# State of the other half's tokens from summed x·K products, multiplied with V's weights once

### Which function is being tuned?

```python
h = rmsnorm(x, g_mix)
z = h @ w_in                     # columns: retention q 512, k 512, v 1024, gate 1024, ...
rq, rk = rotate(rq), rotate(rk) * 128 ** -0.5
# per head, chunk by chunk (C = 128, N = 32 chunks, lg = log(1 - 2 ** (-5 - head)))
k_decay = exp(lg * (C - 1 - idx)); chunk_decay = exp(lg * C)
inner = ((rq @ rk.T) * causal_decay) @ rv
kv    = (rk * k_decay).T @ rv                 # 128 x 256 a head and chunk
state = state * chunk_decay + kv              # carried from chunk to chunk
cross = (rq * q_decay) @ state_before_chunk
y     = rmsnorm(inner + cross) ; ret_branch = (silu(rg) * y) @ w_ret_out
...                                           # dilated attention, merge gates, MLP, gated add
```

### What was edited?

For the other half the state is computed as (sum over tiles of x^T · decayed K)^T · Wv. Each K tile gets the whole decay up to the end of the other half (16 more sets of 4 columns in `rtab`, applied by ScalarE in four multiplications instead of one by GpSimd). Six of the eight 128-row blocks of the 1024 x 512 sum are added up in six PSUM banks over the 16 tiles (`g`); the last two follow from the kept rows and K tiles when two banks are free (`g2`). The sum is copied to `GT` in SBUF (`g_cp`), multiplied with V's weights (`state`), and copied to `R32` (`st_cp`). All 16 row tiles and K tiles are kept, in SBUF that is free until the own tiles. The transposes use one PSUM bank instead of two. The loads are issued in another order: K, Q, V, gate instead of K, V, Q, gate. Own tiles compute what they did.

```diff
@@ -61,35 +61,42 @@
 
 
 STEP_R = 14.0
+STEP_R0 = 27.7
+STEP_G = 3.9
 
 
 def seq_ret():
 
 
     b = {}
-    at = -(NT + 2) * 6.3 - NT * STEP_R
+    at = -(NT + 2) * STEP_G - (NT - 1) * STEP_R - STEP_R0
     for T in range(-2, NT2 + 3):
         b[T] = at
-        at += 6.3 if T < NT else STEP_R if T < NT2 else 10.0
+        at += STEP_G if T < NT else STEP_R0 if T == NT else STEP_R if T < NT2 else 10.0
     ev = []
     for T in range(NT2):
         n = b[T - 2]
-        h = b[T - 1] + (1.75 if T - 1 < NT else 7.8)
+        h = b[T - 1] + (1.75 if T - 1 < NT else 4.4 if T - 1 == NT else 7.8)
         late = T - 2 >= NT
         ev += [(n + (3.0 if late else 0.5), "x_sq", T), (n + (9.3 if late else 1.7), "x_rs", T),
-               (n + (10.4 if late else 3.3), "x_sc", T), (h, "x_tr", T), (h + 0.6, "x_cp", T), (n - 6.0, "x_in", T), (n - 5.9, "r_tab", T)]
+               (n + (10.4 if late else 3.3), "x_sc", T), (h, "x_tr", T), (h + 0.6, "x_cp", T), (n - 9.0, "x_in", T), (n - 8.9, "r_tab", T)]
         s, e = b[T], b[T + 1]
-        if T < NT2 - 1:
-            ev += [(s + (4.6 if T < NT else 5.9), "kd", T)]
         if T < NT:
-            ev += [(s, "k", T), (s + 2.3, "v0", T), (s + 4.05, "v1", T), (s + 4.1, "v_cp", T), (s + 1.8, "k_rope", T),
-                   (s + 3.3, "kf", T)]
+            ev += [(s, "k", T), (s + 1.8, "k_rope", T), (s + 3.3, "kf", T), (e + (3.45 if T < NT - 1 else 1.4), "kd", T),
+                   (e + STEP_G + (2.4 if T < NT - 2 else 1.75) if T < NT - 1 else e + 3.05, "g", T)]
         else:
             f, g = b[T + 1], b[T + 2]
-            ev += [(s, "k", T), (s + 2.0, "q", T), (s + 3.75, "v0", T), (s + 5.75, "v1", T), (s + 8.3, "g0", T), (s + 10.6, "g1", T),
-                   (s + 12.3, "qk_tr", T), (s + 1.8, "k_rope", T), (s + 4.1, "q_rope", T), (s + 4.6, "kf", T),
-                   (s + 7.0, "qf", T), (s + 5.6, "v_cp", T), (s + 10.1, "silu0", T), (s + 12.3, "silu1", T), (s + 12.5, "gn", T),
-                   (s + 13.0, "qk_cp", T)]
+
+            q, y = (10.2, 13.7) if T == NT else (0.0, 0.0)
+            if T == NT:
+                ev += [(s + 4.35, "g_cp", 0), (s + 5.0, "g_cp", 1), (s + 4.9, "g2", 0), (s + 11.9, "g_cp", 2), (s + 17.1, "state", 0),
+                       (s + 20.6, "st_cp", 0), (s + 21.2, "rbf", NT)]
+            if T < NT2 - 1:
+                ev += [(s + 5.9 + q, "kd", T)]
+            ev += [(s, "k", T), (s + 2.0 + q, "q", T), (s + 3.75 + q, "v0", T), (s + 5.75 + q, "v1", T), (s + 8.3 + y, "g0", T),
+                   (s + 10.6 + y, "g1", T), (s + 12.3 + y, "qk_tr", T), (s + 1.8, "k_rope", T), (s + 4.1 + q, "q_rope", T),
+                   (s + 4.6, "kf", T), (s + 7.0 + q, "qf", T), (s + 5.6 + q, "v_cp", T), (s + 10.1 + y, "silu0", T),
+                   (s + 12.3 + y, "silu1", T), (s + 12.5 + y, "gn", T), (s + 13.0 + y, "qk_cp", T)]
             if T < NT2 - 1:
                 ev += [(f + 7.5, "s", T), (f + 8.6, "mt", T), (f + 12.8, "o", T)]
             else:
...
@@ -249,6 +252,21 @@
 
     before = [U for U in range(T) if x_slot(U) == x_slot(T)]
     return before[-1] if before else None
+
+
+def xn_of(k, T):
+
+    return k.xnG[T] if T < NT else k.xn[T % 3]
+
+
+def state_count(T):
+
+    return 4 * (T - NT + 2)
+
+
+
+def g_bank(k, c):
+    return (k.pz[1], k.pz[2], k.ps[0], k.ps[1], k.po[0], k.po[1], k.po[0], k.po[1])[c]
 
 
 def x_count(T):
...
@@ -375,12 +393,21 @@
         self.MT = tile("MT", [128, 512], F32)
         self.rP = tile("rP", [128, 512], BF16)
         self.v = ring("v", [128, 1024], BF16, 3)
+        gt_at = self.at
         self.Rbf = ring("Rbf", [128, 1024], BF16, 2)
         self.qkT = ring("qkT", [128, 1024], BF16, 2)
         self.sgl = ring("sgl", [128, 1024], BF16, 3)
         self.rb = tile("rb", [128, 1024], BF16)
-        self.rt = tile("rt", [128, 12], F32)
+        self.rt = tile("rt", [128, 12 + 4 * NT], F32)
         self.t4 = {k: ring("r4" + k, [128, 4], F32, 2) for k in ("ss", "t", "sd", "rr", "rstd")}
+
+        self.at = gt_at
+        self.GT = tile("GT", [128, 8, 512], BF16)
+
+        self.at = act_at
+        self.kdG = ring("kdG", [128, 512], BF16, NT)
+        self.at = own_at
+        self.xnG = ring("xnG", [128, D], BF16, NT - 2) + self.sgl[1:3]
 
         self.at = act_at + 16384
         self.xt = ring("xt", [128, D], F32, 4)
...
@@ -684,11 +715,33 @@
         T, t = i, i - NT
         if what == "x_tr":
             pe.wait_ge(k.n_xn, T + 1)
-            if (what, T) in PT_BEFORE:
+            if T >= 1:
                 pe.wait_ge(*pt_copied(k, PT_BEFORE[(what, T)]))
-            elif T >= 3:
-                pe.wait_ge(k.n_hT, T - 1)
-            transposes(k.ptb[T % 2 if T <= NT else 0], k.xn[T % 3][:], 8).then_inc(k.n_tr, 1)
+            transposes(k.ptb[0], xn_of(k, T)[:], 8).then_inc(k.n_tr, 1)
+        if what == "g":
+
+            pe.wait_ge(k.r_kdG, T + 1)
+            for c in range(6):
+                ins = pe.matmul(g_bank(k, c)[:], k.xnG[T][:, c * 128:(c + 1) * 128], k.kdG[T][:], start=(T == 0), stop=(T == NT - 1))
+            if T == NT - 1:
+                ins.then_inc(k.r_g, 1)
+        if what == "g2":
+
+            for c in (6, 7):
+                pe.wait_ge((k.r_gc_act, k.r_gc_dve)[c % 2], 1)
+                for U in range(NT):
+                    ins = pe.matmul(g_bank(k, c)[:], k.xnG[U][:, c * 128:(c + 1) * 128], k.kdG[U][:], start=(U == 0), stop=(U == NT - 1))
+                ins.then_inc(k.r_g, 1)
+        if what == "state":
+
+            pe.wait_ge(k.r_gc_act, 4)
+            pe.wait_ge(k.r_gc_dve, 4)
+            for h in range(4):
+                for c in range(8):
+                    ins = pe.matmul(k.po[h // 2][:, h % 2 * 256:(h % 2 + 1) * 256], k.GT[:, c, h * 128:(h + 1) * 128],
+                                    (k.Wv0, k.Wv1)[h // 2][:, c, h % 2 * 256:(h % 2 + 1) * 256], start=(c == 0), stop=(c == 7))
+                if h % 2 == 1:
+                    ins.then_inc(k.r_st, 1)
         if what == "k":
             if T == 0:
                 pe.wait_ge(k.w_rk, 16)
@@ -699,15 +752,17 @@
         if what == "q":
             if t == 0:
                 pe.wait_ge(k.w_rq, 16)
+                pe.wait_ge(k.r_gc_act, 2)
             else:
                 pe.wait_ge(k.r_qB, t)
             proj(BQ, T, k.Wq).then_inc(k.r_bq, 1)
         if what in ("v0", "v1"):
             hf = int(what == "v1")
-            if T == 0:
+            if t == 0:
                 pe.wait_ge(k.w_rv[hf], 16)
+                pe.wait_ge(*((k.r_gc_dve, 2), (k.r_gc_act, 3))[hf])
             else:
-                pe.wait_ge(k.r_vc, 2 * (T - 1) + hf + 1)
+                pe.wait_ge(k.r_vc, 2 * (t - 1) + hf + 1)
             if t >= 1:
                 pe.wait_ge(k.r_sil, 2 * (t - 1) + hf + 1)
             proj((BV0, BV1)[hf], T, (k.Wv0, k.Wv1)[hf]).then_inc(k.r_bv, 1)
...
@@ -992,15 +1040,30 @@
             else:
                 dst = k.hT_own[:, :, t * 128:(t + 1) * 128]
             act.wait_ge(k.n_tr, T + 1)
-            act.copy(out=dst, in_=k.ptb[T % 2 if T <= NT else 0].rearrange("p (c t) -> p c t", c=8)).then_inc(k.n_hT, 1)
+            act.copy(out=dst, in_=k.ptb[0].rearrange("p (c t) -> p c t", c=8)).then_inc(k.n_hT, 1)
+        if what == "kd" and T < NT:
+
+            if T == 0:
+                act.wait_ge(k.c_rt, 16)
+            act.wait_ge(k.r_kf, T + 1)
+            for h in range(4):
+                hs = slice(h * 128, (h + 1) * 128)
+                ins = act.mul(out=k.kdG[T][:, hs], in_=k.kf[T % 2][:, hs], mul=k.rt[:, 12 + 4 * T + h:13 + 4 * T + h])
+            ins.then_inc(k.r_kdG, 1)
         if what == "v_cp":
-            if T >= 3:
-                act.wait_ge(k.r_kv, 2 * (T - 3) + 2)
             if t >= 3:
+                act.wait_ge(k.r_kv, 2 * (t - 3) + 2)
                 act.wait_ge(k.r_o, 2 * (t - 3) + 2)
             for hf in range(2):
-                act.wait_ge(k.r_bv, 2 * T + hf + 1)
+                act.wait_ge(k.r_bv, 2 * t + hf + 1)
                 act.copy(out=k.v[T % 3][:, hf * 512:(hf + 1) * 512], in_=BV[hf][:]).then_inc(k.r_vc, 1)
+        if what == "g_cp":
+            for c in ((4,), (0, 2), (6,))[i]:
+                act.wait_ge(k.r_g, 2 if c == 6 else 1)
+                act.copy(out=k.GT[:, c, :], in_=g_bank(k, c)[:]).then_inc(k.r_gc_act, 1)
+        if what == "st_cp":
+            act.wait_ge(k.r_st, 2)
+            act.copy(out=k.R32[:, 512:1024], in_=k.po[1][:]).then_inc(k.r_R, 2)
         if what in ("silu0", "silu1"):
             hf = int(what == "silu1")
             act.wait_ge(k.r_bg, 2 * t + hf + 1)
...
@@ -1170,6 +1228,13 @@
             else:
                 dve.wait_ge(k.r_kf, NT)
             rope(k.pz[1], k.rtb[T % 3], 1, k.r_qB)
+        if what == "g_cp":
+            for c in ((5,), (1, 3), (7,))[i]:
+                dve.wait_ge(k.r_g, 3 if c == 7 else 1)
+                dve.tensor_copy(out=k.GT[:, c, :], in_=g_bank(k, c)[:]).then_inc(k.r_gc_dve, 1)
+        if what == "st_cp":
+            dve.wait_ge(k.r_st, 1)
```

(70 more changed lines are left out.)

### What does the profiler show before the change?

How to read it: one execution, slowest core, us unless ns; L and a number is a source line. 1 busy time by engine, 2 the same in 40 slices (tenths; PEclk the granted TensorE clock), 3 DMA queues, 4 the chain that set the end, 5 groups by cost and what they waited for, 6 DMA issues and landing times.

```text
span 1685.1 us, 29454 instructions; the slowest of 8 cores (1672.8 to 1685.1 us)
## 1 busy us (share of the span) xinstructions
PE 1521.6 (90%) x8410; PEld 787.8 (47%) x8576; DVE 807.5 (48%) x1344; ACT 638.5 (38%) x1994; POOL 844.0 (50%) x847
## 2 busy tenths in 40 slices
PE   2999999958998899878779998978999999999997
PEld 1555555535665555444434444434444444444443
DVE  1566656637777777788832332321130220302553
ACT  1554565535656566644512222223203013022222
POOL 2566666646776777877831121225406225044443
PEclk8999999979999999999979999999999999999999
DMA  8572111191111611456485112064702320200221
GB/s 163 118 178 85 36 61 48 33 149 50 42 53 49 121 52 55 99 122 140 106 136 122 38 26 56 8 105 90 119 0 51 51 50 8 43 13 10 71 71 76
DMA packets 93804, 122.29 MB, mean 73 GB/s; under 512 B 13776, under 2 KB 73040, under 8 KB 93648
## 3 DMA queue, kind: packets, MB, share of 16 engines
q0 software_dynamic: 45808, 48.93, 19.7%
q1 hardware_dynamic: 47840, 71.46, 13.6%
HBM read 150.16 MB, written 19.14 MB: 100 GB/s over the span
## 4 chain that ended last, share of the span: by engine, by line
PE 78%; DVE 6%; issue 6%; DMA 6%; POOL 2%; ACT 1%; SPq 0%; DVEq 0%; ACTq 0%; POOLq 0%
PE pz L634 46%; PE ps L634 22%; PE pt L639 4%; DMA sb_wb<-w_in 3%; DVE sb_qkf L1234 2%; DMA sb_x_own_rows<-x_own 2%; PE po L634 2%; DVE sb_tB L1208 1%; PE ps L807 1%; DMA sb_oTg<-scr_o 1%; PE ps L652 1%; ACT sb_E L1067 1%; DVE sb_E L1239 0%; DVE sb_tA L1206 0%; PE po L824 0%
## 5 line engine op out<-in xcount | busy, mean ns | idle before, releaser
L634 PE MATMUL pz<-sb_wb,sb_hT_own 128*128 128x512 bf16 x1605 | 389.4, 385 | 3.6
L1382 POOL TENSOR_TENSOR sb_aT<-sb_rl 128x512 bf16<-128x512 f32 x128 | 132.8, 1040 | 248.7 <-ACT sb_rl L973 248.6
L634 PEld LDWEIGHTS pz<-sb_wb,sb_hT_own 128*128 128x128 bf16 x1664 | 177.8, 113 | 139.8 <-issue 8.1
L1477 POOL TENSOR_TENSOR sb_tA<-sb_tA,sb_tB 128x512 f32<-128x512 f32 x117 | 174.4, 1491 | 124.0 <-DVE sb_tB L1208 110.9
L634 PE MATMUL ps<-sb_wdn,sb_aT 128*128 128x512 bf16 x1003 | 222.7, 379 | 1.1
L634 PE MATMUL pz<-sb_actT,sb_wu 128*128 128x512 bf16 x1004 | 222.3, 381 | 1.0
L973 ACT ACTIVATE sb_rl<-pz 128x512 f32<-128x512 f32 x128 | 76.4, 597 | 310.5 <-PE pz L634 303.8
L1301 DVE TENSOR_TENSOR sb_x_t<-ps,sb_x_t 128x512 f32<-128x512 f32 x64 | 44.1, 691 | 277.8 <-PE ps L634 277.6
L634 PE MATMUL pz<-sb_wb,sb_hT_pre 128*128 128x512 bf16 x576 | 145.7, 395 | 30.5 <-DMA sb_wb<-w_in 29.7
L634 PEld LDWEIGHTS pz<-sb_actT,sb_wu 128*128 128x128 bf16 x1024 | 100.3, 98 | 121.2 <-issue 1.8
L634 PEld LDWEIGHTS ps<-sb_wdn,sb_aT 128*128 128x128 bf16 x1024 | 99.4, 98 | 117.7
(11 more groups left out here) (171 smaller groups left out, 2352.3 us busy)
## 6 DMA issues: line engine op xcount, KB each, us to landing
sb_wb<-w_in POOLq DMA_DIRECT2D x15, 1024.0 KB, 20.3
sb_tab<-atabs SPq DMA_DIRECT2D x69, 128.0 KB, 2.6
scr_att<-sb_ut SPq DMA_DIRECT2D x32, 264.0 KB, 2.1
sb_mg<-scr_att SPq DMA_DIRECT2D x16, 528.0 KB, 4.0
sb_xt<-x_pre SPq DMA_DIRECT2D x16, 512.0 KB, 7.8
sb_xt<-x_own SPq DMA_DIRECT2D x16, 512.0 KB, 3.7
sb_wu<-w_up POOLq DMA_DIRECT2D x8, 1024.0 KB, 13.0
sb_wdn<-w_down POOLq DMA_DIRECT2D x8, 1024.0 KB, 17.6
```

The lines of the kernel that those rows point to most:

```text
L634: ins = pe.matmul(out, l, r, start=(i == 0), stop=(i == n - 1))
L1382: pool.tensor_tensor(out=k.aT[:, j, tg * 512:(tg + 1) * 512], in0=k.rl1[u % 2][:], in1=k.rl1[u % 2][:], op=ALU.mult).then_inc(k.e_aT, 1)
L1477: pool.tensor_tensor(out=k.tA[i % 3][:], in0=k.tA[i % 3][:], in1=k.tB[i % 3][:], op=ALU.add).then_inc(k.b_add, 1)
```

### What were the times without the change?

| | before |
|---|---|
| time, median of 3 runs | 1687.66 us (lowest 1687.33) |
| profiled execution, its own time | 1686.2 us |
| its span on the slowest core, 4 | 1685.1 us (cores 1672.8 to 1685.1) |
| granted TensorE clock, cores 0 to 7 | 0.974 to 0.980 |
| busy: TensorE, VectorE, ScalarE, GpSimd | 90%, 48%, 38%, 50% |
| 40 to 60 us: TensorE, VectorE, ScalarE, GpSimd busy of 20.00 | 19.90, 10.27, 9.69, 10.52 |
| 100 to 120 us: the same; DMA share | 19.89, 14.41, 10.77, 13.71; 0.79 |
| 0 to 20, 20 to 40 us: DMA share | 0.93, 0.91 |
| ScalarE, copy of a transposed tile, mean | 1010 ns |
| ScalarE, read of a square's sum, mean | 190 ns |
| ScalarE, 128x128 from PSUM with a factor, mean | 281 ns |
| GpSimd, sum of K's rotated parts (`kf`), mean | 1871 ns |
| TensorE's waits for V's weights | 2.48 and 5.57 us |

### Faster or slower?

The kernel now needs 0.7% less time.

The changed kernel takes 1675.36 us against 1687.33 us, a ratio of 0.993 with a 95% interval of 0.9917 to 0.9943: faster by 12 us, where 30 were forecast and 1649 to 1668 us stated. (One execution in five of either kernel was disturbed on one die and is left out of the ratio.)

The account below looks back on a forecast made before the run. TensorE was taken to bound the first stage: 22.8 + 16 x 3.9 + 1 + 4 puts tile 16 near 90 us instead of 133.65; less 13.5 for own tile 0, this saves 30 us. Predicted 1657 us, range 1649 to 1668.

Parts of the forecast that it names:

- 3.9 us each: First stage, 16 tiles of the other half: 3.46 us of TensorE and 3.3 of ScalarE, taken as 3.9 with hand-overs.
- 4 us of waits in all: First stage: 4 us added for waits for rows or weights, as DMA comes close to its limit.
- what leaves TensorE: First stage, per tile: V's two projections and state update (3.89 us) go, six 512-wide matmuls (1.29 us) come, leaving 3.46.
- ScalarE's four small multiplications: First stage, per tile: perhaps 0.26 us, part of ScalarE's 3.3 us with square, read and copy.
- the price of own tile 0: Own tile 0: 32 512-wide matmuls (6.9 us), 32 half-wide ones (3.5 us) and copies add about 13.5 us once.
- the way to the end: Own tiles and later stages: TensorE's, they keep their lengths, so the first stage's gain reaches the end.
- the start of tile 16: First own tile: starts near 90 us instead of 133.65; less 13.5, this saves 30 us.
- DMA as a sum: Up to 150 us: weight queue 31.8%, row queue 32.7%, 97 us in all, nearly all due before own tile 0 ends.
- the lower clock: First stage and own tile 0: waits hold TensorE slow, near 7 us a tile, about 1700 us; slower by over 2% 0.03.

### Why the prediction missed: rows did not come every 3.9 us

**The main cause.** The forecast saw TensorE as the limit of the 16 tiles of the other half, 3.9 us each plus 4 us of waits in all. They took 5.37 us each in the mean over the cores, and the term that failed is that of the waits: on the slowest core TensorE stood 19.7 us for transposed rows, and the eight matmuls behind such a wait ran slower besides. The rows arrive in a ring. SyncE's queue holds the rows of tile T+1 behind a rotation table (the factors by which VectorE rotates a tile's K) that waits until the K rotation of tile T-3 has freed its buffer; ScalarE, whose order puts the copy of tile T behind the square of tile T+1, holds TensorE until these rows are there; and K's rotation of tile T closes the ring. One turn took 18.0 us for three tiles, 10.1 of them the row load.

With the queue's order alone changed, the tables asked for about two tiles later so that the last thing rows wait for is mostly their own buffer, tile 16, the first own tile, started 10.0 us earlier (98.0 against 108.0) and the kernel took 1667.5 us. With the rows put one table further back, and nothing else, tile 16 started 19.5 us later and the kernel took 1693.7 us in its one execution, more than before the change. The rows' own load time went the other way: 9.7 us in the median where the stage was shorter and 5.8 where it was longer, against 9.0 (each on the run's slowest core, from 40 to 100 us). Same bytes, same matmuls: the order of the queue sets the step, as long as a row load is long enough to fill the ring.

**Right: what leaves TensorE.** V's projections and the state update are gone from the 16 tiles, and undisturbed tiles follow each other in 3.69 us, under the 3.9 assumed. ScalarE's four small multiplications took 391 ns each and not 260; with the square, its read and the copy that makes 3.8 us a tile, still within that step.

**Right: the price of own tile 0 and the way to the end.** From the K projection of tile 16 to its transposes of Q and K took 24.4 us instead of 11.3, 13.1 more where 13.5 were forecast. From these transposes to the end the kernels took 1534.6 and 1534.3 us in the mean over the cores. The miss is the start of tile 16 alone: 90 forecast, 108.0 measured in the mean over the cores, 18 us, about what separates 1657 from 1675.

**Wrong: DMA as a sum.** The forecast added up the queues' busy shares, 97 us of engine time to be done by 112 us, and charged 4 us for it. The sum was not the limit: with rows ahead of tables and 13 small table loads left out, all weights and all rows were moved, the DMA share was about 1 from 40 to 100 us, and a tile took 4.0 us. What counted was how long one load takes that others wait for. With three of the six weight loads left out and the queue's order kept, tile 16 started 11.0 us earlier. While no weights were loaded there, rows landed in 4.0 us in the median and the ring held nothing up; once the gate's weights were loaded beside them, rows took 9.2 us and the waits were back. So it takes both, the ring and the long row load. The Trainium skill (Trainium Kernel Development and Optimization, Key Constraints) says that transfers from the SP, ACT and POOL queues all run on the same 16 DMA engines and interleave; the trace agrees in that rows of SyncE's queue took 4.0 us without and 9.2 us with weights of GpSimd's queue beside them.

**Partly there: the lower clock.** The forecast's way to a slower kernel was TensorE held at the lower of its two levels (1.2 and 2.4 GHz) by waits. (Its own terms for that way, 7 us a tile and 27 for own tile 0, add up to about 1715 us and not to the 1700 that it named.) It did happen in part: after 3.5 to 4.5 us of idling, every three or four tiles on the slowest core, eight matmuls took 2.59 to 3.57 us where others took 1.89, and the granted clock was 0.83 to 0.91 in every stretch of 20 us from 40 to 120 us. It came with the ring's waits and lengthened a turn by 0.7 to 1.7 us; in the run with 13 tables left out, where these waits were 3.5 us in all, the clock was 1.00 in every stretch from 40 to 100 us. The Trainium skill (TensorE: Matmul & The Clock Gate, HAM oscillation — how this bites in real kernels) describes a loop whose waits for DMA let the clock fall, so that the next tile starts slow; the 3.57 us against rows of 1.89 here agree.

**What stays open.** With rows first, tables become the late load: K's rotation waited 13.3 us for them on the slowest core, 7.2 of these for one table issued right behind 768 KB that only the own tiles need. Whether more table buffers alone, or those two loads issued later, would give it back was not tried; the run without 13 of the tables took away their bytes too. ScalarE's order, the copy behind the next tile's square, is seen in the rows as a part of the ring, but no run changed it.

### What carries over to other kernels?

When a stage is made shorter, look in the profile before for rings that are closed but slack: a DMA queue that waits most of the time on a compute step a few tiles back is one, even while no engine waits. Divide the length of a turn by the tiles that it spans; that, and not the sum of bytes, was the step to which this stage could fall. Take the loads in the turn as long as they will be in the shorter stage: rows that had landed in 4.9 us took 9.0 when the same weights were loaded in less time. A turn also passes through every in-order queue on its way, so the position of a load behind another load's wait, or of a copy behind another tile's square, counts like a dependence.

### What did the runs show that was not expected?

Moving one kind of DMA issue by one or two places in a fixed order changed the kernel from 1675.4 to 1693.7 us in one direction and to 1667.5 in the other, with TensorE's program untouched. And a table of 128 KB, which landed in 8.2 us in the median of the changed kernel from 40 to 100 us, took 14.73 us to land when it was issued right behind a 512 KB load in the same queue, which itself took 14.7 us: the small load landed no sooner than the large one ahead of it.
